# First pair of tiles of each network by plain products, rotation tables on GpSimd

## What was changed

- The first pair (j = 0) of each network is made by plain products of the four weight blocks, on upper and lower halves of x, each matmul 512 columns wide. They need only x times its gain as high part and rest, made straight from x (`x_parts` on ScalarE, `x_lows` on VectorE). T1 to T4 are made during these products, for pair 1 on.
- A first pair has no weight sums and no corners.
- The angles of the rotation tables are made on GpSimd, in pairs 2 to 7 of network 0, in steps that wait for one another.
- In the other pairs GpSimd adds two copied corners (`corner_sums`), and VectorE adds that sum to the third one from PSUM; before, VectorE did both, the last one between two tiles in SBUF.
- On ScalarE the copies of the first corners stand ahead of SiLU of the pair before.

The core of the diff:

```diff
-    FIRST_LO = rounded("first_lo", "mix", 11264, D)
-    operand_lo = lambda G, i: OPERAND_LO[G % 2][i] if G + i else FIRST_LO
-    W_HI = [rounded(f"w_hi{n}", b, at, D) for n, (b, at) in enumerate((("ahead", 0), ("ahead", D), ("ahead", 2 * D), ("sq", 0)))]
-    operand_hi = lambda G, i: W_HI[(OPERANDS * G + i) % 4]
-    X_HI = [rounded(f"x_hi{n}", b, at, D) for n, (b, at) in
-            enumerate((("prob", 2048), ("mix", 9216), ("h", 0), ("h", 1024), ("h", 2048)))]
-    lower_hi = rounded("lower_hi", "prob", 0, 2 * D)
-    X_HI[2:2] = [lower_hi[:, 0:D], lower_hi[:, D:2 * D]]
-    X_LO = [rounded(f"x_lo{n}", b, at, D) for n, (b, at) in
-            enumerate((("mix", 2048), ("mix", 6144), ("mix", 1024), ("mix", 3072), ("mix", 4096), ("mix", 5120), ("h", 3072)))]
-    B21_HI, B22_HI = X_HI[2], X_HI[3]
+    FIRST = (0, 2, 1, 3)
+    opens = lambda G: G % FFN_PAIRS == 0
+    operand = lambda G, i: RAW[G % 2][FIRST[i]] if opens(G) else OPERAND[G % 2][i]
+    operand_lo = lambda G, i: RAW_LO[G % 2][FIRST[i]] if opens(G) else OPERAND_LO[G % 2][i]
+    opened = lambda G: G // FFN_PAIRS + (not opens(G))
+    turn = lambda G, i: OPERANDS * G - 3 * opened(G) + i
+    pair_done = lambda G: 2 * turn(G + 1, 0)
+    corners = lambda G: 4 * (G - opened(G))
...
+    t_hi = rounded("t_hi", "h", 0, 3 * D)
+    upper_hi, lower_hi = rounded("upper_hi", "prob", 2048, 2 * D), rounded("lower_hi", "prob", 0, 2 * D)
+    UPPER_HI, LOWER_HI = two_halves(upper_hi), two_halves(lower_hi)
+    UPPER_LO, LOWER_LO = (two_halves(rounded(name, "mix", at, n))[:, :, 0:D] for name, at, n in (("upper_lo", 2048, 8192), ("lower_lo", 1024, 4096)))
+    X_HI = [upper_hi[:, 0:D], upper_hi[:, D:2 * D], lower_hi[:, 0:D], lower_hi[:, D:2 * D]] + blocks_of(t_hi, 0, 3)
+    X_LO = [UPPER_LO[:, 0], UPPER_LO[:, 1], LOWER_LO[:, 0], LOWER_LO[:, 1]] + [rounded(f"t_lo{n}", b, at, D) for n, (b, at) in
+                                                                             enumerate((("mix", 4096), ("mix", 5120), ("h", 3072)))]
     h_flat = h.rearrange("p k t -> p (k t)")
-    B11, B12, B21, B22 = (mix[:, at:at + D] for at in (2048, 5120, 0, 3072))
-    T1, T2, T3, T4 = mix[:, 4096:5120], mix[:, 4096:5120], B12, h_flat[:, 3072:4096]
-    UPPER, LOWER = two_halves(mix[:, 2048:8192]), two_halves(mix[:, 0:6144])
...
+        def corner_sums(G):
+
+            pool.wait_ge(corner_copied, corners(G) + 4)
+            pool.tensor_tensor(V15, V15, V1[G % 2], ALU.add).then_inc(corner_sum, 1)
+
+        def step(ins):
+            ins.then_inc(step_pool, c.one(step_pool))
+            pool.wait_ge(step_pool, c.made(step_pool))
+
+        def rope_angle(n):
+            ang, rnd = SIN[n], SIN[2] if n < 2 else posf
+            step(pool.tensor_scalar(ang, posf, cst(C_INV + n), 1.0, ALU.mult, ALU.mult))
+            step(pool.tensor_scalar(rnd, ang, 1 / (2 * math.pi), ROUND, ALU.mult, ALU.add))
+            step(pool.tensor_scalar(rnd, rnd, -ROUND, 1.0, ALU.add, ALU.mult))
+
+        def rope_reduce(n):
+            ang, tmp, rnd = SIN[n], COS[n], SIN[2] if n < 2 else posf
+            for part in TWO_PI:
+                step(pool.tensor_scalar(tmp, rnd, part, 1.0, ALU.mult, ALU.mult))
+                step(pool.tensor_tensor(ang, ang, tmp, ALU.subtract))
+
+        def rope_ends(n):
+            ang, tmp, rnd = SIN[n], COS[n], SIN[2] if n < 2 else posf
+            step(pool.tensor_scalar(tmp, ang, math.pi / 2, 1.0, ALU.add, ALU.mult))
+            step(pool.tensor_scalar(rnd, tmp, math.pi, -2 * math.pi, ALU.is_gt, ALU.mult))
+            step(pool.tensor_tensor(tmp, tmp, rnd, ALU.add))
+            pool.tensor_scalar(ang, ang, SIN_MAX, -SIN_MAX, ALU.min, ALU.max).then_inc(for_act, 1)
+            pool.tensor_scalar(tmp, tmp, SIN_MAX, -SIN_MAX, ALU.min, ALU.max).then_inc(for_act, 1)
...
                 if j == 0:
-                    low(G, 4)
+                    t3_difference(F)
+                    t2_difference(F)
+                    low(G + 1, 0)
                     low_t3(F)
-                    low(G, 5)
+                    low(G + 1, 1)
                     low_t4(F)
-                    low(G, 6)
-                else:
-                    low(G, 3, 4, 5, 6)
+                    low(G + 1, 2)
+                    down_low(G, 0)
+                    down_low(G, 1)
+                    continue
+                low(G, 3)
+                corner_sums(G)
+                low(G, 4, 5, 6)
                 if G not in LAST_OF_RUN:
                     low(G + 1, 0)
                 down_low(G, 0)
                 if G not in LAST_OF_RUN:
                     low(G + 1, 1, 2)
                 down_low(G, 1)
+                if F == 0 and j in (2, 4, 6):
+                    rope_angle(j // 2 - 1)
+                if F == 0 and j in (3, 5, 7):
+                    rope_reduce(j // 2 - 1)
+                    rope_ends(j // 2 - 1)
 
...
+        def x_parts(F, *list_):
+
+            for k in list_:
+                x_ready(act, F, k)
+                v = slice(HALF * (k % 4), HALF * (k % 4) + HALF)
+                act.activation((UPPER_HI if k < 4 else LOWER_HI)[:, :, v], two_halves(x[:, k]), ACT.Copy,
+                               scale=col((COL_FFN1, COL_FFN2)[F % 2] + 8 * (F // 2) + k)).then_inc(x_high, 1)
 
         def high_t1(F):
             act.wait_ge(t14_ready, 2 * F + 1)
+            act.wait_ge(strassen, 2 * turn(FFN_PAIRS * F, 1) + 2)
             act.activation(X_HI[1], T1, ACT.Copy).then_inc(x_high, 1)
...
-                if j:
-                    high(G, 3)
-                    silu(G - 1, 1)
+                if j == 0:
+                    high_t1(F)
+                    high(G + 1, 0)
+                    high_t3(F)
+                    x_root(ACT.Silu)
+                    high(G + 1, 1)
+                    high_t2(F)
+                    high_t4(F)
+                    high(G + 1, 2)
+                    down_high(G, 0)
+                    silu(G, 0)
+                    down_high(G, 1)
+                    continue
+                high(G, 3)
                 corner(G, 0, 0)
                 corner(G, 0, 1)
-                if j == 0:
-                    square(F, 7)
-                    high_t3(F)
-                    corner(G, 1, 0)
-                    high(G, 4)
-                    corner(G, 1, 1)
-                    high_t2(F)
-                    high_t4(F)
-                    high(G, 5)
-                    x_root(ACT.Silu)
-                    high(G, 6)
-                else:
-                    high(G, 4)
-                    corner(G, 1, 0)
-                    corner(G, 1, 1)
-                    high(G, 5, 6)
+                silu(G - 1, 1)
+                high(G, 4)
+                corner(G, 1, 0)
+                corner(G, 1, 1)
+                high(G, 5, 6)
                 if G not in LAST_OF_RUN:
                     high(G + 1, 0)
...
+                def first_product(i):
+
+                    w_hi, w_lo = operand_hi(G, i), operand_lo(G, i)
+                    v_hi, v_lo = (UPPER_HI, UPPER_LO) if i < 2 else (LOWER_HI, LOWER_LO)
+                    pe.wait_ge(w_split, turn(G, i) + 1)
+                    if i == 0 and F % 2:
+                        pe.wait_ge(taken_dve, OUT_TAKEN[F // 2] + KC)
+                    for a in range(2):
+                        if i < 2 and G:
+                            pe.wait_ge((gate_scaled, hidden_ready)[a], 2 * G - 1 + i)
+                        o = two_halves(bank[a + 2 * (i % 2)])
+                        for k in range(KC // 2):
+                            if a == 0 and i in (0, 2):
+                                pe.wait_ge(x_high, highs_before(F) + 2 * i + k + 1)
+                            s, v = slice(T * a + P * k, T * a + P * k + P), slice(HALF * k, HALF * k + HALF)
+                            mm(o, w_hi[:, s], v_hi[:, :, v], start=i < 2 and k == 0, stop=False)
+                            mm(o, w_lo[:, s], v_hi[:, :, v], start=False, stop=False)
+                        for k in range(KC // 2):
+                            if a == 0 and i in (0, 2):
+                                pe.wait_ge(x_low, lows_before(F) + 2 * i + k + 1)
+                            s, v = slice(T * a + P * k, T * a + P * k + P), slice(HALF * k, HALF * k + HALF)
+                            last = mm(o, w_hi[:, s], v_lo[:, :, v], start=False, stop=i > 1 and k == KC // 2 - 1)
+                        last.then_inc(strassen, 1)
...
+                if j == 0:
+                    for i in range(4):
+                        first_product(i)
+                        if i == 1:
+                            x_sums(FFN_SQUARES[F % 2][1])
+                    continue
                 product(0)
                 product(1)
                 product(2)
-                if inside:
-                    down(G - 1, 0, 1)
+                down(G - 1, 0, 1)
                 product(3)
-                if inside:
-                    down(G - 1, 2, 3)
-                else:
```

(165 more changed lines are left out.)

214 lines of the change are left out of this document (84 added, 130 removed).

## What the kernel has to compute

```python
def swiglu(x, wg, wu, wd):
    return (jax.nn.silu(x @ wg) * (x @ wu)) @ wd
...
    cs_a = rope_tables(positions, A_ROPE)
    cs_b = rope_tables(positions, B_ROT)
    cs_c = rope_tables(positions, C_ROT)
    for l in range(DEPTH):
        x = x + 0.5 * swiglu(rmsnorm(x, ffn1_norm[l]), ffn1_wg[l], ffn1_wu[l], ffn1_wd[l])
        h = rmsnorm(x, mix_norm[l]) @ w_in[l]
...
        x = x + o @ w_out[l]
        x = x + 0.5 * swiglu(rmsnorm(x, ffn2_norm[l]), ffn2_wg[l], ffn2_wu[l], ffn2_wd[l])
    return rmsnorm(x, final_norm)
```

## Where the time went without the edit

| | |
|---|---|
| median of 3 runs | 3161.86 us (3157.0 to 3163.52) |
| profiled execution | 3162.52 us, span 3160.7 us |
| TensorE matmuls busy | 2877.9 us (91%) |
| weight loads | 2342.6 us (74%) |
| VectorE | 2123.2 us (67%) |
| GpSimd | 1616.0 us (51%) |
| ScalarE | 1139.4 us (36%) |
| mean granted clock | 0.963 |

### One profiled run, no edit

One profiled execution on the slowest core, in us unless ns is written; L12 is line 12 of the kernel. 1 busy time (PEld: TensorE's weight loads), 2 busy tenths in 40 slices (PEclk: granted clock), 3 DMA queues, 4 the chain that ended last, 5 costly groups with the idle time before them and its releaser, 6 DMA issues.

```text
span 3160.7 us, 48695 instructions
## 1 busy us (share of the span) xinstructions
PE 2877.9 (91%) x19496; PEld 2342.6 (74%) x19496; DVE 2123.2 (67%) x2917; ACT 1139.4 (36%) x2079; POOL 1616.0 (51%) x930
## 2 busy tenths in 40 slices
PE   4888999999899989999999979999999777999897
PEld 4888986667799978999766668999788666555443
DVE  7888876675988898887857678887565775112111
ACT  4333442354333343343325443333434751111111
POOL 6666745446777767776444477776433550000000
PEclk8999999999999999999999999999999888999999
DMA  3222223001222313232220023232331004999997
GB/s 148 81 81 80 87 107 120 21 2 61 87 91 110 110 51 119 88 114 103 92 100 1 1 72 115 87 114 89 123 110 51 21 1 181 390 423 422 424 422 319
DMA packets 51774, 412.51 MB, mean 131 GB/s; under 512 B 5728, under 2 KB 5984, under 8 KB 24416
## 3 DMA queue, kind: packets, MB, share of 16 engines
q1 hardware_dynamic: 51408, 408.03, 33.2%
q0 software_dynamic: 144, 1.38, 0.1%
HBM read 407.29 MB, written 2.10 MB: 130 GB/s over the span
## 4 chain that ended last, share of the span: by engine, by line
PE 71%; DVE 14%; DMA 5%; issue 4%; ACT 3%; POOL 3%; SPq 0%; DVEq 0%; POOLq 0%; ACTq 0%
PE banks L1842 8%; PE banks L1843 8%; PE banks L1844 8%; PE banks L1793 5%; PE banks L1662 5%; PE banks L2137 5%; DMA experts<-moe_w 5%; PE banks L1859 5%; PE banks L1860 5%; PE banks L1861 5%; PE banks L2148 3%; PE banks L1907 2%; PE banks L1741 2%; PE banks L1920 2%; PE banks L1935 2%
## 5 line engine op out<-in xcount | busy, mean ns | idle before, releaser
L925 POOL TENSOR_TENSOR ring_lo<-ring,w_hi 128x1024 fp32r<-128x1024 f32 x263 | 701.6, 2671 | 316.3 <-ACT w_hi L1049 304.7
L1842 PE MATMUL banks<-x_lo,w_hi 128*128 128x256 f32 x2464 | 713.7, 290 | 133.8 <-ACT ffn_more L1112 54.5
L1842 PEld LDWEIGHTS banks<-x_lo,w_hi 128*128 128x128 f32 x2464 | 478.8, 194 | 149.5 <-issue 103.6
L1843 PE MATMUL banks<-x_hi,w_hi 128*128 128x256 f32 x1760 | 504.8, 287 | 0.0
L1844 PE MATMUL banks<-x_hi,ring_lo 128*128 128x256 f32 x1576 | 451.9, 287 | 0.0
L1049 ACT ACTIVATE w_hi<-ring 128x1024 fp32r<-128x1024 f32 x264 | 278.5, 1058 | 457.1 <-PE banks L1844 454.6
L1843 PEld LDWEIGHTS banks<-x_hi,w_hi 128*128 128x128 f32 x1760 | 344.4, 196 | 4.9
L1844 PEld LDWEIGHTS banks<-x_hi,ring_lo 128*128 128x128 f32 x1576 | 306.9, 195 | 0.0
L1859 PE MATMUL banks<-ffn_hidden,down_hi 128*128 128x512 f32 x704 | 276.5, 393 | 7.3 <-DVE ffn_hidden L2509 7.3
L1860 PE MATMUL banks<-ffn_hidden,down_hi 128*128 128x512 f32 x704 | 276.3, 392 | 0.0
L1861 PE MATMUL banks<-ffn_hidden,down_lo 128*128 128x512 f32 x704 | 275.7, 392 | 0.0
(11 more groups left out here) (426 smaller groups left out, 7004.1 us busy)
## 6 DMA issues: line engine op xcount, KB each, us to landing
experts<-moe_w SPq DMA_DIRECT2D x47, 2048.0 KB, 20.2
ring<-ffn_w SPq DMA_DIRECT2D x43, 2048.0 KB, 7.8
experts<-moe_w SPq DMA_DIRECT2D x48, 1024.0 KB, 19.2
ring<-mix_w SPq DMA_DIRECT2D x24, 1536.0 KB, 6.8
ring<-second_w SPq DMA_DIRECT2D x16, 1536.0 KB, 6.6
ffn_more<-ffn_w SPq DMA_DIRECT2D x44, 512.0 KB, 3.8
mix<-ffn_w SPq DMA_DIRECT2D x44, 512.0 KB, 8.1
expert_table<-moe_w SPq DMA_DIRECT2D x16, 1024.0 KB, 15.8
```

The source lines that it names most:

```text
L925: pool.tensor_tensor(operand_lo(G, i), OPERAND[G % 2][i], operand_hi(G, i).bitcast(F32), ALU.subtract).then_inc(w_split, 1)
L1842: mm(o, w_hi[:, s], v_lo[:, k], start=i in (0, 4) and k == 0, stop=False, skip_group_check=True)
L1843: mm(o, w_hi[:, s], v_hi[:, k], start=False, stop=False, skip_group_check=True)
```

## A guess before measuring

TensorE was taken as the bound away from network starts, VectorE's chain as last at the starts. Savings of 48 us at the starts and 33 from the tables, together 81, gave 3081 us, range 3045 to 3122.

## Measured

Change in run time: -2.2%.

| | before | changed |
|---|---|---|
| median | 3161.59 us (4 runs, 3157.0 to 3163.52) | 3091.38 us (4 runs, 3088.89 to 3094.34) |
| ratio, 95% interval | | 0.978 (0.9763 to 0.9797) |
| profiled execution | 3162.52 us, span 3160.7 us | 3089.53 us, span 3087.7 us |
| mean granted clock | 0.963 | 0.975 |

The account below looks back on a forecast made before the run.

Parts of the forecast that it names:

- the tables' gain: First network's other pairs: 43 us of rotation-table work leave VectorE's queue, less 10 for delayed weight halves, 33 us saved.
- 15, 14, 5 and 14 us, together 48: Starts of the four networks: about a quarter of 59, 54 and 54 us and 5 of 43 saved, net.
- longer products: First pair of each network: 96 matmuls of 512 columns for 168 of 256, 22 us instead of 20, about 8 altogether.
- VectorE's chain still ends last: At a network's start, VectorE's remaining squares, mean, reciprocal, gate and hidden part still finish last; no separate size.
- what GpSimd would lose: First network: table steps on GpSimd, some 13 us a table, delay weight halves; 10 us taken off the tables' 43.
- the danger: GpSimd has room for table steps on the whole, but not in a pair that gets ten microseconds at once.
- The feared way to slower: GpSimd, with corner sums in 40 other pairs, becomes last; each loses 3 us, ending at 3180 us; slower 0.04.

## Looking back

### Why the prediction was right in sum, and wrong in where the tables' gain comes from

The ledger at the last gate of the last network, each part added to those above it. One trace stands behind each line, so the two small ones are within what a trace can tell; by the timed ratios the four parts are 44.8, 16.1, -3.8 and 12.3 us, each with some 5 us to either side:

| part | ahead of the one above |
|---|---|
| plain first pair of each network | 49.4 us |
| corner copies ahead of SiLU | 14.0 us |
| last corner sums on GpSimd | -2.0 us |
| tables on GpSimd | 6.1 us |
| whole change | 67.5 us |

- **Main cause: the plain first pair.** With it alone the kernel took 3112.7 us instead of 3157.4, 45 of the 70 us, and was 49.4 us ahead at the last gate. Before, a network's first seven products needed differences of x, sums of weights and corners, mostly in VectorE's queue ahead of the first hidden part; in the start of network 2 (they are counted from 0) TensorE waited 6.06 us for a rest of x and 7.30 us for that hidden part. Plain products need none, and TensorE works on them while VectorE makes the rest for pair 1; those waits are now 3.81 us for GpSimd's first weight rest and 1.29 us for the hidden part. The forecast took 15, 14, 5 and 14 us, together 48, as saved in the four networks, net of longer products. With the first pair alone they gained 12.2, 14.1, 7.7 and 15.3. So this step held in size, though the share taken, a quarter of each start, had no working behind it. Its reading that VectorE's chain still ends last held only in part: GpSimd's weight rest is the longer wait at every start.
- **The longer products cost about what was forecast**, 2 us a network. Before, seven matmuls of 256 columns started within 0.83 us and one of 512 took 0.23, which gives 22 us for 96 wide matmuls where 168 narrow ones took 20. In the changed kernel the 96 of network 2 start within 22.9 us, mostly 0.232 us apart. The Trainium skill (TensorE: Matmul & The Clock Gate, "Wait — 56ns, not 53.3ns?") gives N / 2.4 GHz plus about 2.5 ns from start to start of back-to-back matmuls, by which estimate it would be 0.109 and 0.216 us; this trace has 0.119 and 0.23, and the measurement decides. In network 2 this pair ran at a granted clock of 1.00 (the 2.4 GHz level) from 1096 to 1124 us, where the start before, with those two waits in it, had 0.86.
- **A part of the start's gain is given back, which the forecast left out.** First gates come 15.9, 18.7, 16.0 and 20.2 us earlier in the whole change, 70.8 in all, and networks 1 to 3 then lose 6.6, 6.0 and 5.6 us of it up to their last gate. In network 2 pair 1 comes 35.9 and pair 2 another 33.3 us later, instead of 32.2 and 30.9. With the first pair alone it is 34.8 and 30.9. Of the other 3.5 us 2.3 come with the corner sums on GpSimd, which has the weight rests of pair 1 to make as well. The raw weights of pair 2 also came late, as their load stands in the queue behind one that waits for GpSimd; with that load issued as soon as the plain products are done the trace shows 10 us less in the four networks, but the timed ratio stayed (0.9777 against 0.978).
- **Wrong step: the tables.** The prediction read the 43 us that network 0 took longer as VectorE's queue being too long, and booked 33 us (43 less 10) for the move to GpSimd. The pairs 2 to 9 of network 0 gained only 17.3 us, and 12.5 are gained as well when the kernel before gets one edit, the two corner copies ahead of SiLU (277.6 instead of 290.1 us; 3147.4 us in all, 0.9966 of the time before). What made the table steps dear was an in-order queue: a step on VectorE held the second gate, ScalarE's SiLU waited for it up to 7.1 us, and behind SiLU stood the copies for TensorE's second product. The prediction booked nothing for the order of copies and SiLU, though the trace of before names that copy as the end of seven waits, 31.4 us. With this order in place, the move itself is worth 6.1 us at the last gate (12 by the timed ratios, 0.9819 with tables on VectorE against 0.978). What the move is worth with SiLU still ahead of the copies was not measured, so the 17.3 us are shared out in one order of edits only. That the forecast came within 11 us has luck in it: 14.0 us came from the new order, for which nothing was booked, and stood in for a part of the tables' 33.
- **Wrong size: what GpSimd would lose.** Booked were 10 us; the pairs 2 to 9 of network 0 stay 25.6 us above eight undisturbed ones. A table took GpSimd 16 us, not 13. The prediction's own working does not give 13 either: half of GpSimd's mean operation before (231.25 us for 91, so 2.54 us each), fourteen times, is 17.8 us. Eleven steps came in one lump of 14.0 us, behind which the next weight rest arrived some 6 us late, three times. With the same 42 steps spread, six behind each of seven pairs, those 25.6 us came down to 10.5 in the trace. The prediction named the danger and gave it less than half its weight.
- **The feared way to slower did not come about.** It was GpSimd last in every pair at 3 us each, and 3180 us; 40 times 3 us on top of the forecast 3081 would be 3201. TensorE did wait for GpSimd's weight rests in three pairs of network 0 and near each start; elsewhere a pair takes 31.1 us instead of 30.9. The corner sums moved to GpSimd show no gain: with first pairs and copies changed and the tables on VectorE the ratio is 0.9807 without them and 0.9819 with them. They shorten the way from the last gate of network 1 to the first of network 2 from 52.1 to 46.5 us, and the pairs lose 9.3 us in all.

What stays open: whether the load order and the spreading of steps gain anything in time. Traces say 10 and 15 us, the timed medians 1 and 3, with intervals of 5 us to either side; each of the two traces is of the quickest of four executions, 4.9 and 4.7 us below the median, where the changed kernel's is 1.9 below, and that makes up a part of the difference. Whether the remaining wait goes away when the second product's copies stand ahead of SiLU too was not tried, nor what the tables gain by GpSimd without the new order, nor what the whole change makes with the tables left out.

### What to carry to other kernels

At a boundary where a bound engine waits for the preparation of a cheaper algorithm, the plain one for the first tile can be worth more than its extra work (here some 2 us a network for a net gain of about 12, 49.4 us over four networks). Before work is moved off an engine that seems late, follow the wait from the bound engine back through each in-order queue: here a new order of two copies in a third engine's queue alone brought 12.5 us in the late pairs, where the whole change brought 17.3. An engine with room on average still stalls others by one long lump; cut side work to less than what is free in one period.

### What the runs showed of the hardware

In the undisturbed pairs VectorE has fewer instructions and yet is busy longer. Four pairs of network 2, before and then in the changed kernel (length; PE, PEld, DVE, ACT, POOL; granted clock; DMA share, GB/s):

```profile
1338.80:1462.40 123.60, 123.60 (x866) 115.66 (x865) 110.03 (x137) 48.23 (x61) 93.01 (x37) 1.00 0.29 103
```

```profile
1286.80:1411.00 124.20, 124.20 (x866) 115.82 (x865) 115.31 (x128) 47.62 (x60) 103.73 (x41) 1.00 0.28 103
```

VectorE has 128 instructions instead of 137 and is busy 115.3 instead of 110.0 us, while GpSimd went from 93.0 to 103.7. A sum or difference of two 128x1024 tiles in SBUF takes 1.22 us at 1109.45, with GpSimd idle, and 3.43 us at 1111.72 (both rows stand in the start of network 2 above), while GpSimd makes a difference of two such tiles:

```profile
1110.81 3.25 POOL L908 TENSOR_TENSOR mix<-mix 128x1024 f32<-128x1024 f32 x1 [7.37 <-DVE mix L2488]
```

The Trainium skill (GPSIMD Engine Reference, "8. Key points") says that GpSimd shares its SBUF interfaces with VectorE, with contention for VectorE instructions that have two SBUF inputs; the rows agree. So moving a two-tile sum to GpSimd gives VectorE less than its own duration.

On GpSimd the table step that compares and multiplies (line 961) took 2.77 to 2.78 us three times, where a multiplication of a 128x512 tile took 0.62 to 0.69; with the steps spread it took 1.92 to 1.98.
